# The ring of split weights of a transformer block begins 64 bytes further on, modulo 128

**Profile.** How to read it: one execution, slowest core, us unless ns; L and a number is a source line. 1 busy time by engine, 2 the same in 40 slices (tenths; PEclk the granted TensorE clock), 3 DMA queues, 4 the chain that set the end, 5 groups by cost and what they waited for, 6 DMA issues and landing times.

```text
span 408.8 us, 7192 instructions; the slowest of 8 cores (407.4 to 408.8 us)
## 1 busy us (share of the span) xinstructions
PE 394.2 (96%) x2729; PEld 358.3 (88%) x2729; DVE 284.3 (70%) x559; ACT 263.1 (64%) x523; POOL 0.9 (0%) x5
## 2 busy tenths in 40 slices
PE   3999999999999999999999999999999999999994
PEld 1788787798999999999789999999999998888883
DVE  2577956479898999989875895747667675534335
ACT  3598659799898898665556874636464656343214
POOL 0000000000000000000000000000000000000000
PEclk9999999999999999999999999999999999999998
DMA  7999920067736463117753684766656495865002
GB/s 196 322 295 296 352 113 0 2 231 243 249 123 239 160 228 130 54 52 220 245 154 104 205 249 166 219 194 206 196 145 189 156 272 180 267 201 200 1 0 105
DMA packets 21459, 73.12 MB, mean 179 GB/s; under 512 B 2384, under 2 KB 3120, under 8 KB 21424
## 3 DMA queue, kind: packets, MB, share of 16 engines
q1 hardware_dynamic: 21136, 72.26, 55.0%
q10 hardware_dynamic: 288, 0.39, 0.3%
HBM read 71.60 MB, written 1.05 MB: 178 GB/s over the span
## 4 chain that ended last, share of the span: by engine, by line
PE 88%; DMA 4%; DVE 3%; ACT 2%; issue 1%; SPq 0%; DVEq 0%; ACTq 0%
PE bank L1829 10%; PE bank L1831 10%; PE bank L1830 10%; PE bank L1878 5%; PE bank L1876 5%; PE bank L1877 5%; PE bank L1428 3%; PE bank L1430 3%; PE bank L1429 3%; PE bank L1457 3%; PE bank L1603 3%; PE bank L1474 3%; PE bank L1458 3%; PE bank L1604 3%; PE bank L1605 3%; DMA raw_f<-pre_feat 3%
## 5 line engine op out<-in xcount | busy, mean ns | idle before, releaser
L953 DVE SCALAR_TENSOR_TENSOR wl<-raw,gains,wh 128x512 fp32r<-128x512 f32 (+1 forms) x127 | 91.8, 780 | 15.5 <-ACT wh L561 15.4
L1829 PE MATMUL bank<-ht_hi,wh 128*128 128x256 f32 x352 | 99.3, 282 | 0.1
L1831 PE MATMUL bank<-ht_hi,wl 128*128 128x256 f32 x352 | 99.1, 281 | 0.0
L1830 PE MATMUL bank<-ht_lo,wh 128*128 128x256 f32 x352 | 99.1, 281 | 0.0
L561 ACT ACTIVATE wh<-raw,gains 128x512 fp32r<-128x512 f32 (+1 forms) x127 | 85.1, 739 | 15.8 <-DMA raw<-w_gu 6.5
L1829 PEld LDWEIGHTS bank<-ht_hi,wh 128*128 128x128 f32 x352 | 66.2, 188 | 0.5 <-issue 0.5
L1830 PEld LDWEIGHTS bank<-ht_lo,wh 128*128 128x128 f32 x352 | 66.3, 188 | 0.0
L1831 PEld LDWEIGHTS bank<-ht_hi,wl 128*128 128x128 f32 x352 | 66.2, 188 | 0.0
L951 DVE TENSOR_TENSOR wl<-raw,wh 128x1024 fp32r<-128x1024 f32 x22 | 26.7, 1224 | 21.2 <-ACT wh L559 20.9
L559 ACT ACTIVATE wh<-raw 128x1024 fp32r<-128x1024 f32 x22 | 23.0, 1058 | 25.9 <-PE bank L1878 17.3
L1457 PE MATMUL bank<-wh,x_hi 128*128 128x512 f32 (+1 forms) x72 | 29.9, 417 | 7.2 <-ACT wh L561 6.3
(11 more groups left out here) (239 smaller groups left out, 783.7 us busy)
## 6 DMA issues: line engine op xcount, KB each, us to landing
raw<-w_gu SPq DMA_DIRECT2D x44, 512.0 KB, 5.3
raw<-w_down SPq DMA_DIRECT2D x22, 512.0 KB, 4.7
raw_f<-pre_feat SPq DMA_DIRECT2D x16, 512.0 KB, 6.5
raw_t<-pre_tok SPq DMA_DIRECT2D x16, 512.0 KB, 4.8
raw<-w_in SPq DMA_DIRECT2D x15, 512.0 KB, 8.5
raw<-w_out SPq DMA_DIRECT2D x8, 512.0 KB, 4.6
home<-w_in SPq DMA_DIRECT2D x4, 512.0 KB, 12.9
home<-w_kz SPq DMA_DIRECT2D x4, 272.0 KB, 8.8
```

The costliest lines, as they stand in the source:

```text
L953: e = dve.scalar_tensor_tensor(out=lo[:, c], in0=src[:, c], scalar=g, in1=hi[:, c].bitcast(F32), op0=ALU.mult, op1=ALU.subtract)
L1829: pe.matmul(out, w_hi, hi, start=k == 0 and m % 2 == 0, stop=False)
L1830: pe.matmul(out, w_hi, lo, start=False, stop=False)
L1831: e = pe.matmul(out, w_lo, hi, start=False, stop=k == KT - 1 and m % 2 == 1)
```

**Starting point.**

| | before |
|---|---|
| median of three runs | 411.86 us |
| profiled execution, its own time | 410.54 us |
| its span on the slowest core | 408.8 us |
| TensorE matmuls, busy | 394.2 us, 2729 of them |
| TensorE weight loads, busy | 358.3 us |
| VectorE, busy | 284.3 us |
| ScalarE, busy | 263.1 us |
| read from HBM | 71.60 MB |
| granted TensorE clock, mean of the cores | 0.995 to 0.998 of full speed |

**Computes.**

```python
proj = rms_norm(h, mix_norm_g) @ w_in            # 1024 -> 2320 columns, then split
att = rms_norm(sliding_window_sink_attention(q_a, k_a, v_a, attn_sinks), attn_out_norm_g)
S = a_chunk * S + einsum('thk,thv->hkv', k_dec, v)      # recurrence over chunks of 64 frames
o_g = norm(einsum('thk,hkv->thv', q_g, S)) * silu(r_g)
h = h + concatenate([att, o_g]) @ w_out
u = rms_norm(h, ffn_norm_g)
h = h + (silu(u @ w_ffn_gate) * (u @ w_ffn_up)) @ w_ffn_down    # hidden width 2816
return rms_norm(h[:, 64:], final_norm_g)
```

**Patch.** Two tiles of 16 words (64 bytes) per partition, which nothing reads or writes, are allocated ahead of the ring and behind it. The seven `wh` and seven `wl` slots begin 64 bytes later; every tile behind the ring begins 128 bytes later, so its place modulo 128 bytes stays what it was.

```diff
     raw = [sbuf(f"raw{i}", [P, D]) for i in range(RAW_SLOTS)]
+    sbuf("ring_before", [P, 16])
     wh = [sbuf(f"wh{i}", [P, D], F32R) for i in range(RING)]
     wl = [sbuf(f"wl{i}", [P, D], F32R) for i in range(RING)]
+    sbuf("ring_behind", [P, 16])
     cst = sbuf("cst", [P, HEAD_CST + 4 * P + 2])
```

**After the run.** Run time stayed within half a per cent, down by 0.46%.

The changed kernel took 409.99 us (median of 13 runs, 408.99 to 411.12); the kernel before took 411.69 us in the runs made beside it. The ratio is 0.9954 with a 95% interval of 0.9938 to 0.9969: faster by 0.5%, or 1.7 us. The forecast was 411.9 us and no change. Times are medians of all runs of a kernel; the ratios leave out the few runs in which some cores had a lower granted clock.

A forecast was written before the change was run, and what follows sets the result against it. The prediction took TensorE to bound the kernel nearly everywhere, busy 394.2 of 408.8 us. Its terms were all 0, so 411.86 + 0 = 411.9 us, range 410.3 to 415.0 us.

The forecast's parts named there:

- the splits on ScalarE and VectorE: Ring splits: 119 of 747 ns slack on VectorE; 5% slower would grow the first wait by under 0.1 us.
- the ring as the stationary operand: Gate and up stage: 1056 loads of 188 ns lie under 282 ns matmuls; shifted start does not lengthen them; 0.
- only the ring's start address moves: Whole kernel: no instruction, byte or wait added or removed; only the ring's start address moves, by 64 bytes.
- The ring as the moving operand: Down stage and input projections: slices already alternate between starts 64 bytes apart modulo 128, steps do not alternate; 0.
- if the present start is the one that collides: Ring loads: a gain could come the same way as the loss; no size; faster by over 0.5%: 0.10.
- 5 ns a step: Gate and up loads: 5 ns in each of 1056 steps, 5.3 us, giving 417.1 us; slower by over 0.5%: 0.18.

**Why the prediction was wrong.**

**The main cause.** The gate and up stage got faster because the ring's slices, its stationary operand, now start at another distance from its moving operand: 192 bytes instead of 128, modulo 256. The step between the starts of two of its 1056 matmuls fell from 118.7 ns to 113.3 ns on some cores and to 117.8 ns on the others, and the slowest core, which sets the time, had 117.8 ns. That it is the distance, and not the ring's own place, was shown from both sides. With the ring untouched and only the moving operand begun 64 bytes later, the same 113.3 and 117.8 ns appeared, and the kernel took 408.24 us (1.4 us of its gain came from the down stage, whose operand the edit moved by 128 bytes). With both moved, the gain was gone: 120.0 ns on every core and 412.06 us. With everything from the ring on moved by 128 bytes, the distance and the step of 118.7 ns stayed.

**What held.** The kernel is bound by TensorE, and the splits on ScalarE and VectorE do not matter: one of 512 columns on VectorE took 746 ns after 747, and TensorE's one long wait for them is 6.5 us after 6.3.

**The step that failed: the ring as the stationary operand, put at 0.** The prediction argued that a load takes 188 ns, lies under the matmul before it, and takes that long for every tile. The load is still 188 ns, on a core that has gained 5.4 us in the stage as well, so a load of unchanged length doesn't mean an unchanged rate. The term was -0.9 ns a step on the slow cores and -5.4 ns on the quick ones, times 1056. The quantity to read was the distance between starts, and the prediction read it only for another pair of operands.

**The premise behind it.** The prediction said that only the ring's start address moves, which counts places modulo 128 bytes. Modulo 256 bytes all tiles behind the ring moved too, and that counts: with those alone moved by 128 bytes, the step of the gate and up stage went from 118.7 to 120.0 ns and that of the down stage from 232.4 to 226.8 ns. With the ring alone moved by 64 bytes and all else in place modulo 256, the kernel took 410.95 us beside 411.37 us for the kernel before, a gain of 0.2% and not of 0.5%; the two intervals just overlap (0.9962 to 0.9997, and 0.9938 to 0.9969), but none of its 80 core spans was quick, against 37 of 104 in the changed kernel.

**The ring as the moving operand, also put at 0.** This rested on a row of 272-column matmuls, whose moving slices start by turns at two places 64 bytes apart while their steps do not alternate. But from one slice to the next the distance to the stationary partner changes there by 64 bytes modulo 256, so it is never steady; that this hides the effect is argued, not shown. The down stage, whose distance is steady, went from 232.4 ns to 228.9 ns on the quick cores and 233.3 ns on the slow ones, and in other layouts to 226.8 ns. Over its 252 full-width matmuls that last difference is 1.4 us (252 x 5.6 ns).

**The rows that would have told it.** The trace of the kernel before held a fair comparison. The products of `kd_hi` also have 256 moving columns, and their operands start 192 bytes apart modulo 256, which is the distance that the change gave the gate and up stage. In one pass of them, TensorE's timeline on core 1 of the kernel before:

```profile
111.99 0.28 PE L1603 MATMUL bank<-kd_hi,x_hi 128*128 128x256 f32 x1
...
112.33 0.28 PE L1603 MATMUL bank<-kd_hi,x_hi 128*128 128x256 f32 x1
...
112.67 0.28 PE L1603 MATMUL bank<-kd_hi,x_hi 128*128 128x256 f32 x1
```

Three steps in 0.34 us are 113.3 ns each. In another pass of the same core:

```profile
99.10 0.28 PE L1603 MATMUL bank<-kd_hi,x_hi 128*128 128x256 f32 x1
...
99.45 0.28 PE L1603 MATMUL bank<-kd_hi,x_hi 128*128 128x256 f32 x1
...
99.80 0.28 PE L1603 MATMUL bank<-kd_hi,x_hi 128*128 128x256 f32 x1
```

Here three steps take 0.35 us, on average over the pass 117.8 ns each. Both steps of the changed kernel were there, beside a gate and up stage at 118.7 ns in the same trace.

**The size of the gain.** In 13 runs of the changed kernel 37 of 104 core spans were quick (below 404 us, median 401.7 us) and 67 slow (median 407.2 us), against a median of 408.5 us for the kernel before. Each run had three to seven slow cores, so it ended with a slow one. A slow core gains 1.2 us in the gate and up stage (125.9 to 124.7 us), gives 0.2 us back in the down stage (first to last start 61.3 to 61.5 us), and is 1.3 us quicker in all. The 0.3 us that are left may lie in the input projection, which reads the ring as the down stage does: its median step (of those under 240 ns) fell from 230 or 231 to 229 ns, an estimate of 0.2 to 0.4 us over 216 matmuls. But the gate and up stage began no earlier in the profiled execution, so that isn't shown. The slowest core's median went from 409.5 to 408.1 us. A quick core gains 5.4 us and 1.0 us there, 6.4 of its 6.8 us, and none of this reaches the slowest core. So the kernel's 1.7 us (1.3 to 2.6 by the interval) is in the main what a slow core gained. The prediction named a way to a gain, "if the present start is the one that collides", with no size, and a chance of 0.10 for any gain over 0.5%. Its 5 ns a step, put on the side of a loss, is close to what a quick core gained; that is luck, as the figure came from no row.

**What the quick cores are worth.** With two extra transposes ahead of each of four later gate chunks, each core changed steps at three of the four places, no core had the slow step throughout, and the kernel took 407.9 us, 2.1 us less than the changed kernel despite the added work.

**A page that bears on it.** The Trainium skill, "SBUF — State Buffer", in the section "A bandwidth-pool intuition that's wrong", gives TensorE a second independent read port for weight loads beside the one for the moving operand. By that the place of one operand should not touch the pace of the other. The runs differ with it where independence is concerned: at one granted clock (0.995 to 0.999) and with loads of 188 to 192 ns, the same pair of tiles ran at 113.3, 117.8, 118.7 or 120.0 ns a step, by the distance of their starts and, at 64 and 192 bytes, by which of two steps the core had settled into. The measurement decides; where in the chip the two meet is not shown.

**Open.** What decides between 113.3 and 117.8 ns at an interruption isn't settled. Nor is why, with the ring alone moved (distance 64), the long row behind the last transposes had 117.8 ns on all eight cores, though three of them began the stage at 113.3 ns. Nor is whether the rule repeats every 256 bytes or only at some greater distance: no run moved a tile by 256 bytes with its partner left in place.

**What to carry to other kernels.**

In a stage bound by TensorE, read the distance between starts of matmuls on every core, not the durations of the slowest, and compare it with rows of the same column count elsewhere in the trace; two values at one clock mean that the place of the operands is worth a try. Then move one operand by 64 or 128 bytes at a time and look at each stage by itself: moving all behind the ring by 128 bytes cost one stage 1.4 us (127.3 us after 125.9), brought another 1.4 us (59.9 us after 61.3), and looked like no change. On several cores count the quick ones: a step that a core may or may not get is worth to the whole what the slowest core gets of it.

**What the runs showed of the hardware that was not expected.**

- The step of a row of 256-column matmuls with alternating weight loads depended on the distance, modulo 256 bytes, between its moving and its stationary operand: 120.0 ns at 0, 118.7 ns at 128, 113.3 or 117.8 ns at 192 and at 64. The last 24 matmuls of the kernel have 256 columns too, with the ring moving, and agree: 118.8 to 120.0 ns before (128), 113.3 ns on two cores and 117.8 ns on six in the changed kernel (64), 113.6 to 113.9 ns on all with the ring alone moved (192), 119.7 ns with the rest alone moved (0). With 512 columns it was 226.7 or 226.8 ns at 0, 232.4 ns at 128, 228.9 or 233.3 ns at 64, 233.3 ns at 192. Distance 0 was the best for 512 columns and the worst for 256.
- At 192 bytes there are two steady steps, and a core keeps the one it has until something else comes into the row: in the changed kernel over 984 matmuls, up to the end of the stage. Two transposes were enough to change it at 24 of 32 places.
- Adding transposes to a stage bound by TensorE made the kernel faster, 407.9 us after 409.99 us, because they spread the quick step over all cores.
